# Six modulation tiles of a decoder step moved behind the feed-forward stage, and the samples' residual joined over all chunks

### What does this kernel compute?

```python
def ada_params(c, w, b):
    mod = jnp.einsum('bd,de->be', jax.nn.silu(c), w) + b
    return jnp.split(mod[:, None, :], 6, axis=-1)      # sh1, sc1, g1, sh2, sc2, g2
...
def swiglu(h, wg, wu, wd):
    return jnp.einsum('btf,fd->btd', jax.nn.silu(h @ wg) * (h @ wu), wd)
...
# layer 0: attention and RWKV mixer, then a dense feed-forward stage
x = x + g2 * swiglu(modulate(x, norm2_g[0], sh2, sc2), ffn_w_gate, ffn_w_up, ffn_w_down)
# layer 1: pooling mixer, then 8 experts, top 2
y, buf = pool_mixer(modulate(x, norm1_g[1], sh1, sc1), ...)
x = x + g1 * y
x = x + g2 * moe_ffn(modulate(x, norm2_g[1], sh2, sc2), router_w, router_b, wg, wu, wd)
```

### What was edited?

The order of the second layer's modulation tiles is split. Tiles 0 to 5 stay in the feed-forward stage, two in the first pass and one in each of the next four. Tiles 6 to 11 are loaded behind the last down tile and multiplied in the pool mixer: four behind the transposition of the pool rows, two behind that of the last tokens. Their folds share one PSUM bank, which the bank rotation skips while it is held, and VectorE adds all their biases in one instruction within the second norm. The gate rows are built later: two behind the norm's product, two behind the rank product. In the last feed-forward group VectorE adds each down result to the samples' sums, applies the gate to all chunks in two instructions, and then makes the prompt residuals; the fifth group's separate sample residual is gone.

```diff
--- before.py
+++ after.py
@@ -106,6 +106,9 @@
     return c
 
 
+EARLY_MODS = [(0, 1), (2,), (3,), (4,), (5,), ()]
+
+
 def weight_tiles():
 
     tiles = [("ada0", i) for i in range(4)]
@@ -115,7 +118,8 @@
     tiles += [("gate", 0), ("up", 0)]
     for i in range(6):
         tiles += [("gate", i + 1), ("up", i + 1)] if i < 5 else []
-        tiles += [("ada1", 2 * i), ("ada1", 2 * i + 1), ("down", i)]
+        tiles += [("ada1", k) for k in EARLY_MODS[i]] + [("down", i)]
+    tiles += [("ada1", k) for k in range(6, 12)]
     return tiles
 
 
@@ -165,9 +169,11 @@
 
 
     def __init__(self, tiles):
-        self.tiles, self.n, self.owner, self.at = tiles, 0, [None] * len(tiles), {}
+        self.tiles, self.n, self.owner, self.at, self.held = tiles, 0, [None] * len(tiles), {}, set()
 
     def open(self, pe, name, freed):
+        while self.n % len(self.tiles) in self.held:
+            self.n += 1
         b = self.n % len(self.tiles)
         self.n += 1
         if self.owner[b] is not None:
@@ -1165,10 +1171,18 @@
             def fold(layer, i):
 
                 k = 12 * layer + i
-                b = banks.open(pe, f"fold{layer}_{i}", (s("mod_ready"), k + 1))
+                late = k >= 18
+                if not late:
+                    b = banks.open(pe, f"fold{layer}_{i}", (s("mod_ready"), k + 1))
+                elif i == 6:
+                    b = banks.open(pe, "fold_late", (s("mod_ready"), 19))
+                    banks.held.add(banks.at["fold_late"])
+                else:
+                    b = banks["fold_late"]
+                at = 36 * (i - 6) if late else 0
                 pe.wait_ge(s("ada_copied"), k + 1)
                 for j in range(4):
-                    last = mm(b[:, 9 * j:9 * j + 9], adap[layer][:, k % 2, P * j:P * (j + 1)], K("fold"), True, True)
+                    last = mm(b[:, at + 9 * j:at + 9 * j + 9], adap[layer][:, k % 2, P * j:P * (j + 1)], K("fold"), True, True)
                 last.then_inc(s("folded"), 1)
 
             pe.wait_ge(*once("c_copied"))
@@ -1711,7 +1725,7 @@
                 w = tile(TILES.index(("down", i)))[:, 0:nf // P * D].rearrange("p (c f) -> p c f", f=D)
                 pe.wait_ge(s("act_ready"), FGRP[i][0] // P + nf // P)
                 for j in range(DC):
-                    b = banks.open(pe, f"down{i}_{j}", (s("ff_added"), DC * i + j + 1))
+                    b = banks.open(pe, f"down{i}_{j}", (s("ff_added"), DC * i + j + 1) if i < 5 else (s("res"), DC + j + 1))
                     for c in range(nf // P):
                         last = mm(b[:, 0:N], w[:, c, P * j:P * (j + 1)], ffact[:, i % 2, c, :], c == 0, c == nf // P - 1)
                     last.then_inc(s("down_mm"), 1)
@@ -1721,12 +1735,11 @@
             for i in range(6):
                 if i < 5:
                     hidden(i + 1)
-                ada(1, 2 * i)
-                ada(1, 2 * i + 1)
+                for k in EARLY_MODS[i]:
+                    ada(1, k)
                 down(i)
-                fold(1, 2 * i)
-                fold(1, 2 * i + 1)
-
+                for k in EARLY_MODS[i]:
+                    fold(1, k)
 
             mean_square(2)
             pe.wait_ge(s("pool_rows"), 16)
@@ -1738,6 +1751,11 @@
             for c in range(4):
                 last = pe.transpose(b[:, 120 * c:120 * (c + 1)], prow[0:120, P * (4 + c):P * (5 + c)], ident[0:120, 0:120])
             last.then_inc(s("pb_mm"), 1)
+            for i in (6, 8):
+                ada(1, i)
+                ada(1, i + 1)
+                fold(1, i)
+                fold(1, i + 1)
 
             pe.wait_ge(s("h_ready"), 3 * DC)
             for half in range(2):
@@ -1745,9 +1763,12 @@
                 for c in range(4):
                     last = pe.transpose(b[0:NS + 16, P * c:P * (c + 1)], hT[:, 4 * half + c, NP - 16:N], ident)
                 last.then_inc(s("hl_mm"), 1)
-            pe.wait_ge(s("mod_ready"), 24)
-            pe.wait_ge(*once("gate_spread"))
-            for n in range(4):
+            ada(1, 10)
+            ada(1, 11)
+            fold(1, 10)
+            fold(1, 11)
+
+            def gate_rows(n):
                 w = (P, NS)[n // 2]
                 b = banks.open(pe, f"gr{n}", (s("hl_copied"), n + 3))
                 for c in range(4):
@@ -1755,6 +1776,7 @@
                     v = silucT[:, j, :] if n // 2 else modT[1][:, 40 + j, 0:1].to_broadcast([P, P])
                     last = mm(b[0:w, P * c:P * (c + 1)], v, ident, True, True)
                 last.then_inc(s("hl_mm"), 1)
+
             pe.wait_ge(s("poolw_loaded"), 16)
             for j in range(DC):
                 b = banks.open(pe, f"pool{j}", (s("res3"), j + 1))
@@ -1765,7 +1787,10 @@
                               c == 0, c == 1)
                 last.then_inc(s("pool_mm"), 1)
             mean_square(3)
-
+            banks.held.clear()
+            pe.wait_ge(s("mod_ready"), 19)
+            gate_rows(0)
+            gate_rows(1)
 
             b = banks.open(pe, "route", (s("logits"), 3))
             for blk, (t0, w) in enumerate(BLK):
@@ -1792,6 +1817,9 @@
                 we = BLK[e][1]
                 last = mm(b[0:P, 3 * NE:4 * NE], K("ones")[0:we, 0:P], pick[0:we, e, :], e == 0, e == 2)
             last.then_inc(once.give("rank_mm"), 1)
+            pe.wait_ge(*once("gate_spread"))
+            gate_rows(2)
+            gate_rows(3)
             for n in range(6):
                 t0, w = BLK[n // 2]
                 b = banks.open(pe, f"xb{n}", (s("htok_ready"), n + 7))
@@ -2090,10 +2118,8 @@
                     act.wait_ge(s("act_ready"), n - 1)
                 me.give(act.activation(ffsilu[:, n % 2, :], banks[f"gate{n}"][:, 0:N], ACT.Silu), s("silu_ready"))
                 if n >= 4 and (n % 4 == 3 or n == FF // P - 1):
-                    ada(1, 2 * (n // 4) - 2)
-                    ada(1, 2 * (n // 4) - 1)
-            ada(1, 10)
-            ada(1, 11)
+                    for k in EARLY_MODS[n // 4 - 1]:
+                        ada(1, k)
             square_all(2)
             root(2)
             for half in range(2):
@@ -2102,23 +2128,33 @@
                 me.give(act.activation(exts[:, 4 * half:4 * half + 4, :, 1:16],
                                        banks[f"pb{half}"][:, 0:480].rearrange("p (c b r) -> p c b r", c=4, r=PBUF),
                                        ACT.Copy), s("pbuf_copied"))
+            for i in range(6, 10):
+                ada(1, i)
             for half in range(2):
                 act.wait_ge(s("hl_mm"), half + 1)
                 copy(hlast[0:NS + 16, 512 * half:512 * (half + 1)], banks[f"hl{half}"][0:NS + 16, :], s("hl_copied"))
-            act.wait_ge(s("mod_ready"), 24)
-            me.give(act.activation(silucT[:, :, :].rearrange("p c (b t) -> p c b t", t=NT), spread(modT[1][:, 40:48, 1:9], 3, NT),
-                                   ACT.Copy), once.give("gate_spread"))
-            for n in range(4):
+            ada(1, 10)
+            ada(1, 11)
+            square_all(3)
+            root(3)
+
+            def gate_rows(n):
                 w, dst = ((P, gate_p), (NS, gate_s))[n // 2]
                 act.wait_ge(s("hl_mm"), n + 3)
                 copy(dst[0:w, 512 * (n % 2):512 * (n % 2 + 1)], banks[f"gr{n}"][0:w, :], s("hl_copied"))
-            square_all(3)
-            root(3)
+
+            act.wait_ge(s("mod_ready"), 19)
+            me.give(act.activation(silucT[:, :, :].rearrange("p c (b t) -> p c b t", t=NT), spread(modT[1][:, 40:48, 1:9], 3, NT),
+                                   ACT.Copy), once.give("gate_spread"))
+            gate_rows(0)
+            gate_rows(1)
             act.wait_ge(*once("ext_done"))
             for n in range(6):
                 w = BLK[n // 2][1]
                 act.wait_ge(s("ht_mm"), n + 1)
                 copy(htok[0:w, n // 2, 512 * (n % 2):512 * (n % 2 + 1)], banks[f"ht{n}"][0:w, :], s("htok_ready"))
+            gate_rows(2)
+            gate_rows(3)
             act.wait_ge(s("pool_stored"), 16 * (2 + NB))
             for n in range(6):
                 w = BLK[n // 2][1]
@@ -2168,9 +2204,18 @@
                 do(TS(gainT[i][:, :, :], mod(i, 1), 1.0, None, ALU.add))
                 do(TT(gainT[i][:, :, :], gainT[i][:, :, :], g, ALU.mult))
 
+            def mods_late():
+
+                dve.wait_ge(s("folded"), 24)
+                do(TT(modT[1][:, 24:48, :], banks["fold_late"][:, 0:216].rearrange("p (j m) -> p j m", j=24),
+                      spread(vT[:, 0, 72:96], 2, 9), ALU.add), s("mod_ready"))
+                gains(3)
+
             def mean_of(i):
                 dve.wait_ge(s("ms_ready"), i + 1)
                 do(TS(rstd[:, :], banks[f"ms{i}"][:, 0:N], 1.0 / D, RMS_EPS, ALU.mult, ALU.add), s("ms_read"))
+                if i == 3:
+                    mods_late()
                 dve.wait_ge(s("rooted"), i + 1)
                 do(TT(hT[:, :, :], xT[:, :, :], spread(rstd[:, :], 1, DC), ALU.mult))
 
@@ -2186,9 +2231,9 @@
```

(28 more changed lines are left out.)

### Where does the old version spend its time?

The page is one execution under the profiler, slowest core; times in us unless marked ns, Lnnn a source line. Parts: engine busy times, 40 slices in busy tenths (PEclk is TensorE's granted clock), DMA queues, the critical chain, the costliest instruction groups (busy, mean ns, idle before and its releaser), DMA issues.

```text
span 1831.7 us, 28188 instructions
## 1 busy us (share of the span) xinstructions
PE 1671.6 (91%) x11184; PEld 1228.8 (67%) x11185; DVE 362.6 (20%) x779; ACT 230.2 (13%) x458; POOL 90.2 (5%) x142
## 2 busy tenths in 40 slices
PE   5999799889999995977999999999999999999873
PEld 3677676667777774732678798698779678877321
DVE  2225754520111138510000000100001000001002
ACT  2014333210000013200100000100000100000001
POOL 4000420100000004000000000000000000000001
PEclk8999899899999998788999999999999999999987
DMA  9762234732665553059979879899999999999994
GB/s 337 255 238 92 85 97 95 268 125 94 227 230 207 193 194 142 1 210 389 392 242 336 317 286 332 300 348 357 349 342 367 345 317 350 377 348 340 393 387 179
DMA packets 234963, 480.19 MB, mean 262 GB/s; under 512 B 16320, under 2 KB 90436, under 8 KB 234756
## 3 DMA queue, kind: packets, MB, share of 16 engines
q1 hardware_dynamic: 229259, 470.47, 71.7%
q0 software_dynamic: 4080, 5.44, 1.0%
q10 hardware_dynamic: 1552, 3.28, 0.5%
HBM read 472.13 MB, written 7.38 MB: 262 GB/s over the span
## 4 chain that ended last, share of the span: by engine, by line
PE 81%; DMA 7%; DVE 5%; SPq 3%; issue 2%; ACT 1%; ACTq 0%; DVEq 0%
PE bank L1122 79%; DMA ring<-in_moe_w_up 5%; DMA ring<-in_ada_w 1%; SPq L2772 1%; SPq L2779 1%; SPq L2754 1%; DVE wide L2175 0%; DVE wide L2596 0%; DMA ring<-in_state_rwkv 0%; PE bank L728 0%; DVE ring L2458 0%; PE bank L1781 0%; ACT other L761 0%; PE bank L1308 0%; SPq L2803 0%
## 5 line engine op out<-in xcount | busy, mean ns | idle before, releaser
L1122 PE MATMUL bank<-wide,ring 128*128 128x144 f32 (+4 forms) x4560 | 686.7, 317 | 16.5 <-DVE wide L2187 9.3
L1122 PEld LDWEIGHTS bank<-wide,ring 128*128 128x128 f32 (+2 forms) x4560 | 608.1, 183 | 100.0 <-issue 33.9
L1122 PE MATMUL bank<-ring 128*64 128x512 f32 (+4 forms) x1824 | 294.2, 477 | 40.4 <-DMA ring<-in_moe_w_up 26.8
L1122 PE MATMUL bank<-other,ring 128*128 128x144 f32 (+3 forms) x1760 | 269.4, 321 | 0.0
L1122 PEld LDWEIGHTS bank<-other,ring 128*128 128x128 f32 (+1 forms) x1760 | 245.5, 187 | 24.1 <-issue 5.0
L1122 PEld LDWEIGHTS bank<-ring 128*64 128x64 f32 (+2 forms) x1824 | 118.8, 147 | 196.2 <-issue 188.3
L1122 PE MATMUL bank<-ring,other 128*64 128x512 f32 x560 | 128.0, 596 | 8.4 <-ACT other L761 8.4
L834 DVE TENSOR_TENSOR other<-other,bank 64x512 f32<-64x512 f32 (+1 forms) x40 | 24.5, 613 | 442.0 <-ACT other L758 442.0
L1122 PEld LDWEIGHTS bank<-ring,other 128*64 128x64 f32 x560 | 38.4, 137 | 75.4 <-issue 64.3
L852 DVE TENSOR_TENSOR other<-other,bank 128x288 f32<-128x288 f32 (+3 forms) x48 | 20.9, 436 | 339.2 <-PE bank L1122 313.0
L1122 PEld LDWEIGHTS bank<-const,other 64*128 64x128 f32 (+3 forms) x624 | 54.4, 165 | 34.3 <-issue 27.8
(11 more groups left out here) (361 smaller groups left out, 859.8 us busy)
## 6 DMA issues: line engine op xcount, KB each, us to landing
ring<-in_moe_w_gate SPq DMA_DIRECT2D x32, 2048.0 KB, 8.2
ring<-in_moe_w_up SPq DMA_DIRECT2D x32, 2048.0 KB, 12.8
ring<-in_moe_w_down SPq DMA_DIRECT2D x32, 2048.0 KB, 16.7
ring<-in_ada_w SPq DMA_DIRECT2D x24, 2048.0 KB, 11.4
ring<-in_moe_w_gate SPq DMA_DIRECT2D x32, 1536.0 KB, 11.2
ring<-in_moe_w_up SPq DMA_DIRECT2D x32, 1536.0 KB, 14.9
ring<-in_moe_w_down SPq DMA_DIRECT2D x32, 1536.0 KB, 16.5
ring<-in_w_in SPq DMA_DIRECT2D x5, 2048.0 KB, 9.2
```

Source lines behind the costliest of these rows:

```text
L1122: return pe.matmul(out, lhsT, rhs, start=start, stop=stop, skip_group_check=True)
```

### How long did it take before?

| | |
|---|---|
| time, median of 3 runs | 1833.42 us (1832.2 to 1835.81) |
| the profiled execution: its time | 1833.56 us |
| its span in the trace | 1831.7 us |
| TensorE (PE) busy | 1671.6 us, 91% |
| VectorE (DVE) busy | 362.6 us, 20% |
| ScalarE (ACT) busy | 230.2 us, 13% |
| GpSimd (POOL) busy | 90.2 us, 5% |
| DMA, mean over the span | 262 GB/s |
| chain that ended last | PE 81%, DMA 7%, DVE 5% |

### Did it help?

The edit saved 0.76% of the run time.

The changed kernel takes 1819.01 us (median of 4 runs, 1818.62 to 1820.28), the kernel before 1832.81 us beside it: ratio 0.9924, 95% interval 0.9907 to 0.9941, 13.8 us less.

The account below looks back on a forecast made before the run. It took TensorE to bound the feed-forward stage and VectorE's chain the pool mixer. Terms: -14.6 + 0.5 + 1 = -13.1 us, with 1 us more off for routing: 1819.5 us, between 1813 and 1826 us.

Parts of the forecast that it names:

- A tile costs 2.75 us: Feed-forward stage: each modulation tile costs TensorE 2.75 us, two ada tiles taking 3.64 us and their two folds 1.85 us.
- 14.6 us come off ahead of the end of the last down product: Feed-forward stage: six ada products and four folds removed ahead of that end, 10.9 + 3.7 = 14.6 us.
- The joined residual: Behind the last down product: adding all chunks' sample rows first lengthens VectorE's 6.1 us to 6.6, a loss of 0.5 us.
- The moved tiles do not reach the mixer's chain: Pool mixer: four tiles (11 us) before an 8.67 us gap, two (5.5 us) before the pool products; none reaches VectorE's chain.
- The push of the first pool product: Pool mixer: the moved tiles delay the first pool product on TensorE by some 2 us.
- Two gate rows behind the rank product: Behind the rank product: the two gate rows built there may cost about 1 us.
- routing gains 1 us: Routing: TensorE, with shorter gaps, may run it somewhat quicker, taken as 1 us.
- The expert stage's loads still land in time: Expert stage: its first loads start later but have the whole mixer to land.
- The rival named in the prediction: Mixer: moved tiles at half speed, waiting for ScalarE, take over 30 us; pool products some 15 us late, 1837 us; slower 0.03.

### Why the prediction came out right, and where its account was wrong

The main cause of the 13.8 us is the place of the six modulation tiles (a tile is a product of the conditioning with 512 columns of weights, and a fold that sums its partial rows). In the feed-forward stage TensorE is busy throughout, and the tiles lengthened it: from the stage's first tile to the norm behind the stage, 231.64 us became 218.17, 13.47 us less. In the pool mixer VectorE's window sums set the end, and TensorE has room: from that norm to the routing product it is 41.21 us in both kernels, with over 16 us of the tiles' products in between and without them.

A dose confirms it in part. With half of the six tiles' products left out (5.2 us), the old order reached the routing product 3.76 us earlier after the first tile (of the last pair's 1.72 us all but 0.32 went into waits for VectorE), and the new order 0.01 us later. In the new order, though, TensorE was not freed: its granted clock fell to 0.50, and the pool products began 3.06 us later than with all products. That run shows slack on TensorE in the mixer, not a price for 5.2 us of work; the price of zero rests on the two equal lengths of 41.21 us.

Term by term:

- *A tile costs 2.75 us, and 14.6 us come off ahead of the end of the last down product.* Nearly so: the stretch from the first tile to the end of that product fell from 225.52 to 211.40 us, 14.12 us. From one pass to the next with one tile instead of two, the pass fell from 52.12 to 49.50 us (starts of the tiles' products 511.95 and 564.07 before, 512.55 and 562.05 after), so a tile is worth 2.62 us; the rows' durations, which overlap at their ends, gave slightly too much.
- *The joined residual (the samples' gate and sum made for all chunks at once) lengthens the tail behind the last down product by 0.5 us.* As a difference of the two tails it is right: 6.12 us became 6.77. As an account of what the joined residual does it is wrong, and this is the step that failed: the prediction let TensorE alone bound the stage up to the end of the last down product, so that the tiles' whole 14.6 us would come off there, and booked the join as a small loss. In the kernel before, VectorE already ran without a break from the end of the fifth group's down product to 0.53 us ahead of the norm's sums, with 16 chunks of 0.97 us (a prompt step of 0.48 and two sample steps of 0.19 us, and the gaps). Moving the tiles alone, with the residual per chunk as before, gave 10.40 us at the norm (1821.61 us in all): the last down product came only 12.91 us earlier, because TensorE stood 0.93 us in it until VectorE freed its banks, and the tail grew to 8.63 us. The joined residual gave 3.07 us more. Joining alone, with the tiles in the old place, was a loss of 3.39 us at the norm (1834.97 us against 1832.42). So the two parts are not a gain and a small cost: the join turns from a loss into a gain once no folds stand behind the last down product and VectorE is what the norm waits for. The total came out right because whole ends were subtracted, product plus tail, with both parts in place, and so did not need to know which engine owned the tail.
- *The moved tiles do not reach the mixer's chain.* Right: norm to first pool residual 25.23 us in both, norm to routing 41.21 us in both. The push of the first pool product, predicted at 2 us, was 0.25 us (it starts 17.81 us behind the norm's read, 17.56 before): the tiles ran at the speed they had in the feed-forward stage, 3.64 us a pair, and the gate rows' products (3.75 and 1.98 us before) had left that place.
- *Two gate rows behind the rank product (behind the router, ahead of the experts) cost 1 us; routing gains 1 us.* Neither showed. The gate rows took 1.94 us of TensorE's time beside VectorE's planning of the experts, and the first expert product started 56.09 us behind the routing product (56.47 before); the routing product took 7.92 us before and after. That these two terms cancelled in the sum is luck.
- *The expert stage's loads still land in time.* Right: the DMA still moved 346 GB/s from the norm behind the mixer to the routing product, where before it had fallen to 91 GB/s from 9 to 18 us behind the norm ahead of the mixer, and the wait ahead of the first expert product was 7.72 us (7.86 before).

The rival named in the prediction, moved tiles at half speed behind ScalarE's copies and 1837 us in all, needed the clock to be low in the mixer. It was 1.00 while the tiles ran.

The Trainium skill's page "VectorE: DVE Perf Modes", section "The TRN2 errata", says that a vector instruction from SBUF pays a fixed cost on top of its elements, and gives (N + 151) / 0.96 ns for an fp32 sum of two tensors. This case's traces agree: 0.19 us for 32 elements, 0.42 for 256, 2.56 for 2304. By that rule, as an estimate, 0.16 of the 0.19 us of a 32-element step is fixed cost. Behind the fifth group's down product the kernel before makes 32 such steps; the changed kernel makes eight small sums and two joined steps.

What stays open: why the two kernels with half of the products take 10.6 us longer behind the router. In the old order TensorE has as many matmul records there as with all products (6410), is busy 5.1 us longer and stands 5.6 us longer, nearly all of that in one wait (5.59 us). That the tokens choose other experts there is likely, but was not tried.

### What carries over to other kernels?

Work that nobody needs yet should leave a stage whose engine is never idle for one where another engine sets the end; its price was zero there, where it kept clear of that engine's chain. One dose taken out at both places tests this, but look in the trace whether the engine's time really fell: here, in the new place, half of the products left out did not free the engine, because its clock fell. When work leaves an engine, look at once which engine is next: here VectorE was done only 0.5 us ahead of TensorE, and without shorter work on VectorE 3 of the 13.5 us would not have been gained. Where the parts of a change interact, judging each against the kernel before can give the wrong sign: the joined residual lost 3.39 us in the old order and gained 3.07 us in the new one.

### What did the runs show of the hardware?

TensorE's granted clock differed with what stood in its gaps. In the stretches of the windows view (from:to, length, then busy us and instructions of PE, PEld, DVE, ACT and POOL, granted clock, DMA share, GB/s), TensorE had no work for 8 us in the mixer before and then ran at 0.60 of the clock, a mix of the levels of 2.4 and 1.2 GHz:

```profile
692.00:700.00 8.00, 0.00 (x0) 0.00 (x0) 5.62 (x10) 3.06 (x5) 0.00 (x0) 0.81 1.03 404
700.00:709.00 9.00, 7.45 (x40) 6.33 (x40) 8.79 (x8) 3.27 (x6) 8.08 (x5) 0.60 0.23 91
```

In the changed kernel the tiles fill that time, and the clock stays at 2.4 GHz; the first two gate rows, now behind the product of the norm that follows the mixer, took 2.05 us instead of 3.75. The routing product is at 1.2 GHz all the same, behind a stretch with 2.05 us of work in 6.8:

```profile
679.00:690.00 11.00, 11.00 (x100) 5.56 (x98) 8.49 (x14) 5.37 (x9) 2.21 (x2) 1.00 0.57 196
713.00:719.80 6.80, 2.05 (x16) 1.87 (x17) 5.17 (x9) 3.79 (x7) 0.00 (x0) 0.86 0.86 346
719.80:727.70 7.90, 7.88 (x49) 7.85 (x49) 2.14 (x7) 0.00 (x0) 0.00 (x0) 0.50 0.03 10
```

With half of the moved products left out, TensorE waited 1.67 us behind the first pair, the next pair of tiles ran at 1.2 GHz, and 16 records took the 3.64 us that 32 take at 2.4 GHz:

```profile
682.00:689.00 7.00, 7.00 (x33) 4.00 (x33) 6.90 (x11) 1.19 (x2) 4.15 (x2) 0.50 0.39 143
```

With the residual joined alone, a wait of 1.78 us and two folds stood ahead of the norm's product. The clock was lower in it, and 4.13 us became 5.82:

```profile
686.00:692.00 6.00, 6.00 (x22) 4.48 (x22) 3.54 (x13) 3.33 (x6) 0.00 (x0) 0.72 1.06 387
```

In the changed kernel a longer wait, 2.35 us, stands right ahead of the same product. There the clock stayed at 2.4 GHz, and the product took 4.30 us:

```profile
672.00:679.00 7.00, 4.80 (x23) 3.21 (x24) 5.53 (x14) 4.83 (x9) 0.00 (x0) 1.00 0.85 295
```

So the length of a wait alone does not tell here whether the clock falls; what decides it was not tried.

The Trainium skill's page "TensorE: Matmul & The Clock Gate", section "The HAM clock gate", says that the low clock is the default and that activity releases it. The rows of the mixer agree. The routing rows do not show it: the engine was busy for 7.88 of 7.90 us, and the granted clock was 0.50.
